# Routing one chunk closer to the scores, with a new order of mixing on ScalarE and VectorE

### What is the reference?

```python
h = _rmsnorm(x, norm1_g)                                   # x: 1 x 1024 tokens x 1024
q, k, v, u = jnp.split(h @ w_in, ...)                      # 512, 128, 128, 512 columns
o_attn = _windowed_gqa(q, k, v, sink_logits)               # 8 heads of 64, |t-s| <= 128, ALiBi, sink
o_pool = _pool_mixer(u, pool_w, pool_scale)                # centred means over windows 2/4/8/16, minus u
gates = jax.nn.sigmoid(h @ w_gate + b_gate)                # 2 x 1024
merged = gates[0] * (o_attn @ w_branch[0]) + gates[1] * (o_pool @ w_branch[1])
x = x + merged @ w_out
h2 = _rmsnorm(x, norm2_g)
q = (h2 @ w_query).reshape(B, S, 8, 2, 128)
scores = jnp.einsum('bshpc,hpnc->bshpn', q, sub_keys)      # 8 heads x 2 halves x 128 keys
top_s, top_i = lax.top_k(scores, 16)                       # then 16 x 16 candidates, the best 16
best_s, best_pos = lax.top_k(cand_s, 16)                   # expert_idx, gate = softmax(best_s)
act = gelu(jnp.einsum('thkd,td->thk', u_table[expert_idx], h2)) * gate
x = x + jnp.einsum('thk,thkd->td', act, v_table[expert_idx])
out = _rmsnorm(x, norm_final_g)                            # 16384 experts
```

### What does the change do?

- VectorE's routing has an offset of one chunk less behind the scores, in other portions between the mixing work; the softmax's denominators (`soften`) come after 8 routing steps and ahead of the branch products. One iteration of the loop goes, and its steps run in the loop's tail.
- ScalarE divides the probabilities ahead of an expert exponential, copies the turned probabilities with none between, and copies the turned `merged` ahead of one.
- In the tail, `gate_experts` comes at steps 52 to 92 of the last 96 (before: 9 to 49), and the first dense sums after the routing.
- The scatters alternate among the four tiles, and their lists have 16 slots in place of 8, so that VectorE waits for none.
- The pooling reads its own 128 rows and one block of 16 edge rows, in place of three blocks of 128.
- The first weights come in two halves and lie in another region, the inputs of tile 0's attention are loaded ahead of the first block's end, and a square root is called early in the first block.

```diff
-        win_sb = region1[:, 0:KC * 1280].rearrange("p (k n) -> p k n", k=KC)
+        win_sb = region2[:, 6144:6144 + KC * 1280].rearrange("p (k n) -> p k n", k=KC)
...
+                        if t == TILES - 4:
+                            sp.wait_ge(pads_out, 6 * 16)
+                            for stored in (qT_out, kT_out, v_out, u_out):
+                                sp.wait_ge(stored, 16 * 2)
+                            load_logit_inputs(sp, 0)
+                            load_values(sp, 0)
...
+                    nc.scalar.activation(small[:, 15:16], small[:, 14:15], ACT.Sqrt)
                     measure(0)
...
-                        pe.wait_ge(win_in[part], 16)
+                        pe.wait_ge(win_first if part == 0 else win_in[part], 16)
...
+                            if part == 0 and k == 4:
+                                pe.wait_ge(win_in[0], 16)
...
-        CELLS = 8
+        CELLS = FIRST
+        SCATTER_TILES = (0, 0, 0, 0, 0, 1, 0, 1, 0, 1, 2, 1, 2, 1, 2, 1, 2, 3, 2, 3, 2, 3, 1, 3, 2, 3, 0, 3, 1, 3, 2, 3)
...
-                heads = sorted((t * 4 + hd, t, hd) for t in range(DENSE) for hd in range(PEER_HEADS))
-                for _, t, hd in heads:
+                for place, t in enumerate(SCATTER_TILES):
+                    hd = SCATTER_TILES[:place].count(t)
...
                     for g in range(GROUPS):
-                        for b in range(3):
-                            last = nc.tensor.matmul(bank[:, g * P:(g + 1) * P], uw[:, b, g * P:(g + 1) * P],
-                                                    band_sb[:, b, g, :], start=(b == 0), stop=(b == 2))
+                        part = slice(g * P, (g + 1) * P)
+                        nc.tensor.matmul(bank[:, part], uw[:, part], band_sb[:, 0, g, :], start=True, stop=False)
+                        last = nc.tensor.matmul(bank[:, part], uw_edge[0:2 * REACH, part],
+                                                band_sb[0:2 * REACH, 1, g, :], start=False, stop=True)
...
-                def probs_turned(t, r):
+                def probs_turned(t):
                     for hd in range(QH):
-                        if hd == 4:
-                            weigh_experts(r)
...
-                    r = CHUNKS * (i - 2) - 2
-                    weigh_experts(r - 1)
+                    r = CHUNKS * (i - 2) - 1
...
                         open_gates(i - 1)
+                    if i <= TILES:
+                        weigh_experts(r - 1)
                     if now:
                         attend(i)
                     if routed:
                         score(i - 2, 0)
-                        weigh_experts(r)
+                    if now:
+                        divide(i)
+                    weigh_experts(r)
+                    if routed:
                         score(i - 2, 1)
                     if now:
-                        divide(i)
-                        probs_turned(i, r + 1)
+                        probs_turned(i)
+                    if i <= TILES:
+                        weigh_experts(r + 1)
...
                         score(i - 2, 2)
+                    if before:
+                        output(i - 1)
                     if i <= TILES:
                         weigh_experts(r + 2)
                     if before:
-                        output(i - 1)
                         measure(i - 1)
...
-                        if r < FIRST:
-                            if r >= CELLS:
-                                t, c = divmod(r - CELLS, CHUNKS)
-                                dve.wait_ge(scattered[t], 16 * CK * (c + 1))
...
-                        route_step(CHUNKS * (i - 2) - 2 + s // STEPS, s % STEPS)
+                        route_step(CHUNKS * (i - 2) - 1 + s // STEPS, s % STEPS)
...
-                for i in range(TILES + 2):
+                for i in range(TILES + 1):
...
-                    route(i, 0, 16)
+                    route(i, 0, 8)
+                    if now:
+                        soften(i)
                     for c in range(2):
                         for b in range(2):
                             if before:
                                 branch(i - 1, c, b)
-                            route(i, 16 + 5 * (2 * c + b), 21 + 5 * (2 * c + b))
-                    if i > TILES:
-                        route(i, 36, 2 * STEPS)
-                        break
-                    if now:
-                        soften(i)
-                    route(i, 36, 50)
+                            route(i, 8 + 4 * (2 * c + b), 12 + 4 * (2 * c + b))
+                    route(i, 24, 42)
...
+                route(TILES, 96, 120)
+                for s in range(4 * STEPS):
+                    route_step(ROUTES - 4 + s // STEPS, s % STEPS)
+                    if s % 10 == 2 and s >= 52:
+                        gate_experts(s // 10 - 5)
...
-                    if s % 10 == 9 and s < 50:
-                        gate_experts(s // 10)
-                    if s % 5 == 2 and 55 < s < 57 + 5 * SUMS:
-                        add_dense(0, s // 5 - 11)
...
+                        if g == 1 and m < SUMS // 2:
+                            add_dense(0, 2 * m)
+                            add_dense(0, 2 * m + 1)
```

More of the change, by code:

```diff
@@ L29 @@
 TOPK = 16
+REACH = 8
 N_KEYS = 128
@@ L154, in encoder_block @@
         small = keep("small", [P, 16])
-        region1 = keep("region1", [P, 10240])
+        region1 = keep("region1", [P, 9984])
         region2 = keep("region2", [P, 16384])
@@ L176, in encoder_block @@
         win_in = [sem(f"win_in{i}") for i in range(len(IN_PARTS))]
+        win_first = sem("win_first_half_in")
         wb_in = sem("wb_in")
@@ L189, in encoder_block @@
         vw = take(3 * KVW).rearrange("p (b n) -> p b n", b=3)
-        uw = take(3 * PW).rearrange("p (b n) -> p b n", b=3)
+        uw = take(PW)
+        uw_edge = take(PW)
         PT = take(QH * CW).rearrange("p (h b n) -> p h b n", h=QH, b=3)
-        oT = region1[:, 10240 - ATT - PW:10240 - PW].rearrange("p (k n) -> p k n", k=AC)
-        opT = region1[:, 10240 - PW:].rearrange("p (k n) -> p k n", k=AC)
+        oT = region1[:, 9984 - ATT - PW:9984 - PW].rearrange("p (k n) -> p k n", k=AC)
+        opT = region1[:, 9984 - PW:].rearrange("p (k n) -> p k n", k=AC)
         bias_in, qk_in, vu_in = sem("bias_in"), sem("qk_in"), sem("vu_in")
@@ L203, in load_values @@
             sp.dma_start(vw, v_d[rows(t, 3), :].rearrange("(b p) n -> p b n", p=P)).then_inc(vu_in, 16)
-            sp.dma_start(uw, u_d[rows(t, 3), :].rearrange("(b p) n -> p b n", p=P)).then_inc(vu_in, 16)
+            sp.dma_start(uw, u_d[rows(t + 1), :]).then_inc(vu_in, 16)
+            sp.dma_start(uw_edge[0:REACH, :], u_d[bass.ds((t + 1) * P - REACH, REACH), :]).then_inc(vu_in, 16)
+            sp.dma_start(uw_edge[REACH:2 * REACH, :], u_d[bass.ds((t + 2) * P, REACH), :]).then_inc(vu_in, 16)
         with ExitStack() as pctx:
@@ L256, in _ @@
                     for part, (at, n) in enumerate(IN_PARTS):
-                        sp.dma_start(win_sb[:, :, at:at + n], w_in[:, at:at + n].rearrange("(k p) n -> p k n", p=P)
-                                     ).then_inc(win_in[part], 16)
                         if part == 0:
+                            sp.dma_start(win_sb[:, 0:4, at:at + n],
+                                         w_in[0:4 * P, at:at + n].rearrange("(k p) n -> p k n", p=P)
+                                         ).then_inc(win_first, 16)
+                            sp.dma_start(win_sb[:, 4:8, at:at + n],
+                                         w_in[4 * P:8 * P, at:at + n].rearrange("(k p) n -> p k n", p=P)
+                                         ).then_inc(win_in[part], 16)
                             load_fold(0)
+                        else:
+                            sp.dma_start(win_sb[:, :, at:at + n],
+                                         w_in[:, at:at + n].rearrange("(k p) n -> p k n", p=P)
+                                         ).then_inc(win_in[part], 16)
                     for t in range(1, TILES):
@@ L272, in _ @@
                                          ).then_inc(wb_in, 16)
-                    sp.wait_ge(pads_out, 6 * 16)
                     for stored in (qT_out, kT_out, v_out, u_out):
                         sp.wait_ge(stored, 16 * TILES)
-                    by_dve.filled(sp, TILES - 1, 0)
-                    load_logit_inputs(sp, 0)
-                    load_values(sp, 0)
                 @block.gpsimd
@@ L496, in encoder_block @@
         gate_bias = take(2 * D)
-        cell = take(CELLS * CK, U32).rearrange("p (r n) -> p r n", r=CELLS)
         cell_gate = take(CELLS * CK).rearrange("p (r n) -> p r n", r=CELLS)
@@ L507, in encoder_block @@
         x1 = take(D)
-        band_sb = take(3 * GROUPS * P).rearrange("p (b g n) -> p b g n", b=3, g=GROUPS)
+        band_sb = take(2 * GROUPS * P).rearrange("p (b g n) -> p b g n", b=2, g=GROUPS)
         NU, NV, NG, NA, PER = 6, 6, 5, 5, 4
@@ L546, in encoder_block @@
```

(73 more changed lines are left out.)

### What does the profiler show before the change?

The page is one execution under the profiler, slowest core; times in us unless marked ns, Lnnn a source line. Parts: engine busy times, 40 slices in busy tenths (PEclk is TensorE's granted clock), DMA queues, the critical chain, the costliest instruction groups (busy, mean ns, idle before and its releaser), DMA issues.

```text
span 2952.2 us, 23794 instructions
## 1 busy us (share of the span) xinstructions
PE 2791.4 (95%) x7224; PEld 1301.2 (44%) x7224; DVE 2239.1 (76%) x4371; ACT 548.9 (19%) x1496; POOL 1365.8 (46%) x1083
## 2 busy tenths in 40 slices
PE   6998998989889979899999999999999999999996
PEld 4654444444444434344444444444444444444442
DVE  0002258898988788888888888888888788888888
ACT  2223312212222112111111211111111111111112
POOL 1110006677777765144544454544445454445453
PEclk9998999999999989999999999999999999999998
DMA  8999776856868668499999999999999999999997
GB/s 312 350 382 334 245 248 196 269 171 207 254 194 270 188 229 307 179 402 393 411 419 404 419 415 416 413 397 415 408 418 407 414 416 414 399 412 413 415 401 277
DMA packets 343295, 1006.24 MB, mean 341 GB/s; under 512 B 34880, under 2 KB 207040, under 8 KB 258048
## 3 DMA queue, kind: packets, MB, share of 16 engines
q0 software_dynamic: 94496, 555.81, 46.5%
q1 hardware_dynamic: 232160, 415.35, 39.7%
q10 hardware_dynamic: 16512, 33.55, 2.9%
HBM read 939.61 MB, written 65.01 MB: 340 GB/s over the span
## 4 chain that ended last, share of the span: by engine, by line
PE 46%; POOL 16%; DMA 16%; DVE 12%; issue 9%; ACT 1%; SPq 0%; DVEq 0%; POOLq 0%; ACTq 0%
PE bank L945 17%; PE bank L958 16%; POOL expert_gate_scratch L814 14%; DMA region<-in_peer_uv,chosen 13%; PE bank L409 4%; PE bank L937 3%; DVE region L1395 3%; DVE region L1380 2%; POOL region L829 1%; DVE region L1424 1%; DMA expert_gate_scratch<-region 1%; DMA region<-in_w_in 1%; PE bank L927 1%; PE bank L888 1%; PE bank L908 1%
## 5 line engine op out<-in xcount | busy, mean ns | idle before, releaser
L829 POOL DMA_INDIRECT region<-in_peer_uv,chosen x512 | 826.3, 1614 | 934.9 <-DVE region L1395 786.4
L945 PE MATMUL bank<-region 128*128 128x512 f32 x2048 | 890.0, 595 | 14.1 <-ACT region L1082 13.3
L958 PE MATMUL bank<-region 128*128 128x512 f32 x2048 | 884.4, 592 | 2.9 <-DVE region L1412 2.9
L1380 DVE CUSTOM_DVE_ANT_0 region<-region 128x1024 f32<-128x1024 f32 x512 | 612.2, 1219 | 163.9 <-DMA region<-in_peer_uv,chosen 163.8
L814 POOL DMA_INDIRECT expert_gate_scratch<-region x512 | 509.6, 995 | 436.0 <-DVE region L1346 227.5
L1395 DVE SCALAR_TENSOR_TENSOR region<-region,coef 128x1024 f32<-128x1024 f32 x512 | 655.7, 1281 | 9.2
L945 PEld LDWEIGHTS bank<-region 128*128 128x128 f32 x2048 | 390.4, 191 | 508.7 <-issue 490.4
L958 PEld LDWEIGHTS bank<-region 128*128 128x128 f32 x2048 | 389.0, 190 | 493.0 <-issue 489.0
L1074 ACT ACTIVATE gelu<-dots 128x2 f32<-128x2 f32 x256 | 52.1, 204 | 1325.9 <-DVE dots L1380 1325.8
L937 PE MATMUL bank<-region 128*128 128x512 f32 x512 | 227.7, 598 | 5.3 <-issue 5.3
L927 PE MATMUL bank<-region 128*128 128x512 f32 x512 | 225.8, 595 | 3.1 <-ACT region L1047 3.1
(11 more groups left out here) (137 smaller groups left out, 1748.3 us busy)
## 6 DMA issues: line engine op xcount, KB each, us to landing
region<-in_w_gate SPq DMA_DIRECT2D x64, 1024.0 KB
region<-key_weight_scratch SPq DMA_DIRECT2D x64, 1024.0 KB
region<-in_peer_v SPq DMA_DIRECT2D x64, 1024.0 KB, 10.3
region<-in_peer_u_t SPq DMA_DIRECT2D x64, 1024.0 KB, 14.5
expert_gate_scratch<-region ACTq DMA_DIRECT2D x8, 4096.0 KB, 21.9
region<-in_w_out SPq DMA_DIRECT2D x32, 1024.0 KB
region<-expert_gate_scratch SPq DMA_DIRECT2D x128, 256.0 KB, 14.8
region<-in_bias_table SPq DMA_DIRECT2D x8, 1536.0 KB, 9.3
```

The costliest lines, as they stand in the source:

```text
L829: pool.indirect_dma_start(rows_uv[:, n % RING, :], None, peer_uv[:, :], bass.IndirectOffsetOnAxis(chosen[:, n:n + 1], 0)).then_inc(rows_in ...
L945: last = nc.tensor.matmul(bank[:, 0:DT], u_rows[c % NU][:, k, :], h2T_dense[:, k, :], start=(k == 0), stop=(k == KC - 1))
L958: last = nc.tensor.matmul(bank[:, :], a_rows[c % NA][:, t * P:(t + 1) * P], v_rows[c % NV][:, half * BANK:(half + 1) * BANK], start=(q == ...
L1380: nc.vector.tensor_tensor_reduce(out=row, in0=row, in1=h2_now[s % 2], scale=1.0, scalar=0.0, op0=ALU.mult, op1=ALU.add, accum_out=dots[:, ...
```

### How fast was the old version?

| | us |
|---|---|
| median of 3 runs | 2957.44 |
| the profiled execution's own time | 2953.99 |
| its span in the profile | 2952.2 |
| TensorE busy | 2791.4 (95%) |
| VectorE busy | 2239.1 (76%) |
| GpSimd busy | 1365.8 (46%) |
| ScalarE busy | 548.9 (19%) |

### What did the forecast say?

TensorE was taken to bound the kernel, with the winnable time in the mixing loop. Gaps 55, clock 12, pooling 10 and start 4, less 10 at the experts' start, gave 71 us, so about 2886 us, range 2850 to 2928.

### Did it help?

The kernel needs nearly the same time, 0.39% more.

The changed kernel takes 2962.78 us (median of 8 runs) against 2951.41 us of the kernel before on the same chip: ratio 1.0039, 95% interval 1.0027 to 1.0052. It is slower by about 11 us, where 71 us less were forecast. One of the eight executions of the kernel before took 10125.46 us and is left out of the ratio, which compares the undisturbed ones. The profiled execution of after has a span of 2962.1 us (before 2952.2).

What follows compares the result with a forecast made beforehand.

Steps and rivals of the forecast that it cites:

- I take 55 of these 80 us as won: Mixing loop: of TensorE's idle time before branch products, output projection and turns of the probabilities, 55 us would go.
- The three waits named: Mixing loop, TensorE: 23.0 us before branch products, 23.5 before the output projection, 33.2 before turns of the probabilities.
- VectorE's busy share of 86%: Mixing loop, 400 to 1000 us: VectorE, already 86% busy, becomes TensorE's partner in each iteration, so the rest of 80 us stays.
- The clock was to give back 12 us: Mixing loop: TensorE's granted clock, 0.92 to 0.97, would give back some 12 us as the gaps close.
- The pooling was to give 10 us: TensorE's pooling: losing a third of its matmuls would save 10 of 30.4 us.
- The start was to give 4 us: Start of the kernel: it may give 4 us.
- The tail was charged with 10 us: VectorE's last 96 steps: later gates of the first expert blocks and later first dense sums cost 10 us of new idle time.
- The scatters kept up, as forecast: GpSimd: alternating tiles removes most of the 50 us of waiting for the tile's previous scatters; first cells come about one chunk earlier.
- the strongest way to a slower kernel: Experts' start: later gating and sums hold TensorE 85 us or more, giving 2970 us; slower by over 2% had chance 0.04.

### Why was the prediction wrong?

The prediction was 2886 us with a range of 2850 to 2928; the kernel went from 2951.41 to 2962.78 us, ratio 1.0039 (1.0027 to 1.0052).

**The main cause.** The hoped-for gain is missing because VectorE paces the mixing loop of the changed kernel, and the change takes no work from it (2240.2 us busy against 2239.1). With 24 comparisons of VectorE left out, the changed kernel's full iteration went from 123.9 to 100.5 us and the kernel to 2890.6 us, ratio to before 0.9813 (0.979 to 0.9837). With the same comparisons left out of the kernel before, it took 2928.61 us, ratio 0.9925 (0.9907 to 0.9943): there the old order and a scatter that VectorE waits for hold the loop as soon as VectorE is relieved.

The loss of 0.4% goes with the new tail of the loop. In it the gates of the first experts come late, and the first products with V are opened only after VectorE's last 96 routing steps; TensorE waits 14.7 us for them. With the tail of before put back alone, the changed kernel took 2946.67 us, ratio to before 0.9999 (0.9988 to 1.0009). The tail is not all that the changed kernel pays for. The loop's end, from the turn of tile 6's normed rows to the first expert product, takes 119.8 us in place of 107.9, with 17.1 us of waiting for the last norm, and it stays long with the old tail, at 122.4 us; what the old tail wins at the experts' start (97.1 us up to the second group of products with V, in place of 104.6 in the kernel before) makes up for part of it, and 3 us less in the full iterations for another. Which step of the new order makes the last norm late is open: with the routing two chunks behind the scores that wait is still 15.8 to 17.2 us.

**"I take 55 of these 80 us as won" was the step that failed.** The 80 us are TensorE's gaps in the loop. The three waits named were the ones that the change removes: before branch products 23.0 to 0.0 us, before the output projection 23.5 to 8.8, before turns of the probabilities 33.2 to 0.1 us between 250 and 1330 us. But the gaps of the whole kernel shrank by 11.1 us. VectorE's busy share of 86% was taken to leave room for this. In a full iteration of 120.8 us it waits for TensorE for 4.5 us only; the rest of its unrecorded time lies between its own dependent steps. Its floor, the iteration less these waits, is 116.3 us before and 116.1 us after, so that such an iteration could win 4.5 us at most, where the forecast asks for some 10 of each of eight (55, 12 and 10 us together). The new order made it 123.9 us in the same place, since TensorE now waits for VectorE's norm and VectorE right after for TensorE's logits. The new order won most in the last full iteration, where VectorE is busy 78 us: 100.5 us in place of 107.2.

**The clock was to give back 12 us and took more instead.** TensorE is busy 21.0 us longer with 64 matmuls fewer. In the full iteration its granted clock is 0.90 against 0.93 before. Behind gaps of 5.54 and 4.44 us within 20 us, the logits take 10.34 us in place of 6.30. Of the two levels, 1.2 and 2.4 GHz, the rows show the lower one behind such gaps (granted clock 0.50 from 822.4 to 826.0 us), and 1.00 throughout an iteration without any. In the new order it is the routing one chunk closer that brings this: with it put two chunks behind again, TensorE is busy 2790.6 us with the new tail and 2791.0 with the old one, and with the old tail alone still 2809.6. Why the closer routing puts these gaps at the boundary wasn't tried further.

The Trainium skill, "TensorE: Matmul & The Clock Gate", section "Why this matters for your kernels", warns of idle gaps between bursts of matmuls. By that rule gaps of this size cost a stretch at the lower clock as well, and the traces agree: 10.34 against 6.30 us for the logits.

**The pooling was to give 10 us and gave none.** Its group was busy 30.4 us before and 15.5 + 15.4 us after. A third of the matmuls is gone, and the remaining ones start about 0.21 us apart where those of before start 0.115 us apart, as the section on the hardware shows.

**The start was to give 4 us and gave nearly nothing.** The first half of the weights comes sooner (the wait before the first projection is 0.7 in place of 3.2 us), but the later parts are then waited for, and TensorE's first logits start at 223.4 us in place of 224.1.

**The tail was charged with 10 us, and the size is right against the old tail only.** From the first expert product to the second group of V products the changed kernel takes 108.0 us, with the tail back 97.1, and the kernel before 104.6. The way it was told missed that the opening of the banks for V moved behind all routing. And nothing was charged for the loop's end ahead of the experts, which grew by 12 us.

**The scatters kept up, as forecast.** GpSimd's waits for earlier scatters fell from 50.0 to 17.8 us and the last scatter is issued 32 us sooner. With VectorE paced as it is, this is worth nothing by itself.

**The side on which it ended.** The forecast named later gating and sums at the experts' start as the strongest way to a slower kernel, but as one that must cost 85 us to matter. About 11 us were enough, since there was next to no gain to eat.

The rest of the change is worth a little. With the tail and the offset put back, and the weave, the scatters, the pooling and the early loads kept, the kernel took 2939.41 us, ratio 0.9973 (0.9964 to 0.9983). With the tail back the offset of one costs 0.26%, and in the kernel before, changed in nothing else, it costs 0.66%; with the new tail and offset two the ratio was 1.0068, but that kernel also held ScalarE's first expert gelu back, so its excess is not the offset's alone. How the 0.27% divide among weave, scatters, pooling and loads wasn't tried.

### What carries over to other kernels?

Before gaps of the busiest engine are counted as winnable, take one iteration and subtract from its length the waits of the engine that releases them: what is left is that engine's floor, and an order that only removes waits between engines does not go below it. A busy share is not that floor: here VectorE was recorded as busy for 107 of its 116 us, with the rest between dependent short steps. When work is moved from a loop into its tail or past it, look for the first thing the next phase needs and ask which engine opens it, and after what.

### What did the runs show of the hardware?

**Matmuls of 16 and 128 rows in turn start further apart than matmuls of one size.** TensorE's pooling in the kernel before, three matmuls for each of four groups, at a granted clock of 1.00:

```profile
396.07 2.92 PE L865 MATMUL bank<-region 128*128 128x128 f32 x24
398.82 7.03 PE L937 MATMUL bank<-region 128*128 128x512 f32 x16
```

And a part of it after, two matmuls a group, at 1.00 too:

```profile
311.10 0.46 PE L884 MATMUL bank<-region 128*128 128x128 f32 x2
311.49 0.48 PE L885 MATMUL bank<-region 16*128 16x128 f32 x2
311.90 0.49 PE L884 MATMUL bank<-region 128*128 128x128 f32 x2
```

Before, 24 instructions take 2.75 us to the start of the next product, 0.115 us each. After, two take 0.41 us, 0.21 each, and a tile's pooling takes 3.30 us with 16 instructions. The weight loads show the same: each pair starts with its own matmuls, where before all 24 ran through.

```profile
311.07 0.30 PEld L884 LDWEIGHTS bank<-region 128*128 128x128 f32 x2
311.49 0.29 PEld L885 LDWEIGHTS bank<-region 16*128 16x128 f32 x2
```

Whether the change of row count or the partial height alone does it wasn't tried.

The Trainium skill says in "TensorE: Matmul & The Clock Gate", section "Step-by-step: what each phase is for", that the time of a weight load goes by columns and that its row count doesn't matter. The trace agrees for the single load: 0.29 us for two of 16 rows, 0.30 for two of 128. The matmuls show the same, 0.48 and 0.49 us for two.

**The sum of the gaps did not tell what TensorE's clock lost.** In the changed kernel with offset two a full iteration has one wait of 15.0 us and two that sum to 1.1 us; TensorE is idle 15.5 us in all and busy 103.5. In the changed kernel it is idle 13.1 us in four places and busy 110.8 us with the same matmuls, at a granted clock of 0.90 in place of 0.93. Many gaps alone do not do it either: the kernel before is idle 15.0 us, in five waits of 0.7 to 5.6 us, at 0.93. What only the changed kernel has are two gaps of about 5 us close together at the boundary; whether it is this that costs the clock wasn't tried.
